# A two-layer mixture-of-experts trunk: nine weight slots in one ring, 64-row score products, and the next layer's input weights requested last

**Profile.** The page is one execution under the profiler, slowest core; times in us unless marked ns, Lnnn a source line. Parts: engine busy times, 40 slices in busy tenths (PEclk is TensorE's granted clock), DMA queues, the critical chain, the costliest instruction groups (busy, mean ns, idle before and its releaser), DMA issues.

```text
span 1566.9 us, 22639 instructions
## 1 busy us (share of the span) xinstructions
PE 1455.3 (93%) x8683; PEld 811.5 (52%) x8683; DVE 625.3 (40%) x1257; ACT 327.2 (21%) x681; POOL 192.0 (12%) x257
## 2 busy tenths in 40 slices
PE   6999999599999999999889899995999999999897
PEld 5644654455555555554445676453555554555453
DVE  4488331433333333333324455124333333333333
ACT  1230420012112112111211365100211211211120
POOL 2424200100010010000003400001001001000100
PEclk9999999799999999999999999997999999999999
DMA  8210341588999999999900240527699999999994
GB/s 317 88 47 0 112 188 54 230 328 364 420 420 419 420 420 419 421 419 420 403 16 1 85 136 1 215 93 283 275 420 420 420 419 421 420 420 421 420 421 185
DMA packets 82151, 446.70 MB, mean 285 GB/s; under 512 B 20338, under 2 KB 21394, under 8 KB 32944
## 3 DMA queue, kind: packets, MB, share of 16 engines
q1 hardware_dynamic: 76976, 437.54, 68.5%
q0 software_dynamic: 5120, 8.41, 1.5%
HBM read 448.01 MB, written 6.29 MB: 290 GB/s over the span
## 4 chain that ended last, share of the span: by engine, by line
PE 87%; DVE 5%; issue 3%; POOL 2%; ACT 1%; DMA 1%; SPq 0%; DVEq 0%; POOLq 0%; ACTq 0%
PE ps L1366 29%; PE ps L1424 15%; PE ps L1113 13%; PE ps L1388 10%; PE ps L1190 5%; PE ps L1126 4%; PE ps L1343 2%; PE ps L1149 2%; PE ps L1136 2%; DVE x_res L998 2%; PE ps L1376 1%; PE ps L1103 1%; PE ps L1308 1%; POOL head_ss L445 1%; POOL ring L459 1%
## 5 line engine op out<-in xcount | busy, mean ns | idle before, releaser
L1366 PE MATMUL ps<-ring,buf 128*64 128x256 f32 x3904 | 451.6, 384 | 1.7 <-DVE buf L972 1.7
L1366 PEld LDWEIGHTS ps<-ring,buf 128*64 128x64 f32 x3904 | 282.1, 138 | 155.6 <-issue 32.6
L1424 PE MATMUL ps<-ring,buf 128*64 128x512 f32 x1024 | 228.5, 599 | 27.7 <-issue 27.5
L1113 PE MATMUL ps<-w_mix,buf 128*128 128x512 f32 (+3 forms) x704 | 248.2, 513 | 0.0
L1388 PE MATMUL ps<-buf 128*128 128x512 bf16 x768 | 191.2, 386 | 9.7 <-DVE x_res L998 6.0
L1113 PEld LDWEIGHTS ps<-w_mix,buf 128*128 128x128 f32 x704 | 133.8, 192 | 108.9 <-issue 91.2
L998 DVE TENSOR_TENSOR x_res<-x_res,ps 128x512 f32<-128x512 f32 x256 | 170.8, 687 | 40.7 <-PE ps L1388 39.8
L1424 PEld LDWEIGHTS ps<-ring,buf 128*64 128x64 f32 x1024 | 79.9, 138 | 154.0 <-issue 152.5
L982 DVE TENSOR_TENSOR buf<-buf,ps 128x256 f32<-128x256 f32 x64 | 27.0, 421 | 318.4 <-PE ps L1366 318.4
L1388 PEld LDWEIGHTS ps<-buf 128*128 128x128 bf16 x768 | 60.8, 98 | 122.8 <-DVE x_res L998 47.3
L1012 DVE SCALAR_TENSOR_TENSOR buf<-ps,gate_now,buf 128x512 f32<-128x512 f32 x64 | 48.0, 751 | 161.4 <-ACT buf L705 161.4
(11 more groups left out here) (153 smaller groups left out, 1089.1 us busy)
## 6 DMA issues: line engine op xcount, KB each, us to landing
ring<-in_w_down_dram SPq DMA_DIRECT2D x64, 2048.0 KB, 18.4
ring<-in_w_up_dram SPq DMA_DIRECT2D x62, 2048.0 KB, 24.8
ring<-in_w_gate_dram SPq DMA_DIRECT2D x60, 2048.0 KB, 23.4
w_mix<-in_w_out_dram SPq DMA_DIRECT2D x2, 4096.0 KB, 13.7
w_mix<-in_w_gate_dram SPq DMA_DIRECT2D x4, 2048.0 KB, 13.0
ring<-in_w_in_dram SPq DMA_DIRECT2D x1, 6144.0 KB, 27.0
w_mix<-in_w_in_dram SPq DMA_DIRECT2D x3, 2048.0 KB, 26.5
xn_dram<-buf SPq DMA_DIRECT2D x8, 512.0 KB, 2.6
```

Source lines behind the costliest of these rows:

```text
L1113: last = T.matmul(out, src[:, c, cols], w[:, c, lo:hi], start=c == 0, stop=c == CHUNKS - 1)
L1366: last = T.matmul(ps[CAP * hf:CAP * hf + CAP, 1 + part, 0:256], x_c, w[:, c, 256 * hf:256 * hf + 256], start=c == 0, stop=c == CHUNKS - 1)
L1424: last = T.matmul(ps[CAP * u:CAP * u + CAP, 4 + hf, :], h_c, w[u][:, c, 512 * hf:512 * hf + 512], start=c == 0, stop=c == 3)
```

**Timings so far.**

- median of 3 runs: 1568.91 us (1568.69 to 1569.51)
- the profiled execution: 1568.69 us, its span 1566.9 us
- granted TensorE clock over the span: 0.979 of full
- TensorE busy: 1455.3 us (93%)
- VectorE, ScalarE, GpSimd busy: 625.3, 327.2, 192.0 us
- read from HBM: 448.01 MB, mean of all traffic 290 GB/s

**Computes.**

```python
for layer in range(2):
    if layer % 2 == 0: x = even_mixer(x, ...)   # conv + attention of 8 heads over 128 keys picked by 4 index heads
    else:              x = odd_mixer(x, ...)    # 16 query heads, 4 key heads, dilated windows
    x = moe_sublayer(x, ...)                    # 32 experts, 2 per token

rel = relu(einsum('bqhd,bsd->bqhs', iqb, ikf) * IDX_DIM ** -0.5)          # index heads, d = 64
logits = einsum('bqhd,bqjd->bqhj', qb, ks) * hd ** -0.5                   # attention heads, d = 64
h = silu(xb @ w_gate[e]) * (xb @ w_up[e]);  y = h @ w_down[e]             # expert e: three matrices of 2 MB
```

**Patch.** The ring becomes nine slots: slots 0 to 5 in `ring`, 6 to 8 in `w_mix`, and part r of a pass always goes to slot r mod 9. Part p (from 9 on) is requested when p - 8 parts are done. Nine slots and six parts repeat after three pairs, so the loops over pairs have three pairs in one body and four turns in place of one pair in a body and thirteen turns. The next layer's input weights are requested behind the last part, with a wait for 90 parts done written out. Passes after the first (taken only when an expert has more than 64 tokens; no run here takes them) keep six slots. The keys are stored once; score products of head u take the 64 partitions of head u of queries and keys, so `zero_halves`, its semaphore and the second copy in `keys_out` are gone.

```diff
-AHEAD = 3
+SLOTS, IN_RING = 9, 6
@@ buffers
-        kT0 = part(scratch, 10640, 1, 2, TOKENS)
+        kT0 = part(scratch, 10640, 1, TOKENS)
-        idx_kT = part(scratch, 3072, 1, 2, TOKENS)
+        idx_kT = part(scratch, 3072, 1, TOKENS)
-        kT1 = part(scratch, 4096, DIL_KV, 2, TOKENS)
+        kT1 = part(scratch, 4096, DIL_KV, TOKENS)
+        def slot(k, j):
+            n = D_EXPERT if j < 2 else D_MODEL
+            place = ring[:, k, :] if k < IN_RING else w_mix[:, 4096 * (k - IN_RING):4096 * (k - IN_RING + 1)]
+            return place.rearrange("p (c n) -> p c n", n=n)
@@ SyncE, moe
-                steps(3, 0)
+                def again(part, pair, q):
+                    sp.wait_ge(s.parts_done, part - SLOTS + 1)
+                    load(l, q, 2 * pair + ORDER[part % 6][0], ORDER[part % 6][1])
+                for part in range(SLOTS, 18):
+                    again(part, part // 6, part % SLOTS)
+                with sp.Fori(1, 5) as i:
+                    for r in range(18):
+                        sp.wait_ge(s.parts_done, 18 * i + (r - SLOTS + 1))
+                        load(l, r % SLOTS, 2 * (3 * i + r // 6) + ORDER[r % 6][0], ORDER[r % 6][1])
+                for part in range(90, 96):
+                    again(part, part // 6, part % SLOTS)
                 if l == 0:
+                    sp.wait_ge(s.parts_done, 90)
                     load_w_in1()
                     head_gains(1)
@@ ScalarE, keys_out
-                A.activation(kT[0:HEAD, :, 0, cols], src[0:HEAD], ACT.Copy)
-                return A.activation(kT[HEAD:, :, 1, cols], src[HEAD:], ACT.Copy)
+                return A.activation(kT[:, :, PARTS * t:PARTS * t + PARTS], src.rearrange("p (c n) -> p c n", n=PARTS), ACT.Copy)
@@ VectorE
-                zero_halves(m, idx_kT, kT0)
-                zero_halves(m, kT1)
@@ TensorE, attention (the index heads' products likewise)
-                            T.matmul(ps[:, 2 * (n % 2) + u, 0:PARTS * (t + 1)], qT[:, pair, PARTS * t:PARTS * t + PARTS],
-                                     kT[:, kv_of(2 * pair), u, 0:PARTS * (t + 1)], start=True, stop=True).then_inc(m.s_ps, 1)
+                            rows = slice(HEAD * u, HEAD * u + HEAD)
+                            T.matmul(ps[:, 2 * (n % 2) + u, 0:PARTS * (t + 1)], qT[rows, pair, PARTS * t:PARTS * t + PARTS],
+                                     kT[rows, kv_of(2 * pair), 0:PARTS * (t + 1)], start=True, stop=True).then_inc(m.s_ps, 1)
@@ TensorE, moe
+                        experts(0, Place(SLOTS, 0, 0), first_of=b)
+                        experts(1, Place(SLOTS, 1, 0, second=True))
+                        experts(2, Place(SLOTS, 2, 0))
+                        with pe.Fori(1, 5) as i:
+                            for n in range(3):
+                                experts(3 * i + n, Place(SLOTS, n, 2 * i))
+                        experts(last_i, Place(SLOTS, 0, 10), next_x=False)
```

More of the change, by code:

```diff
@@ L3 @@
 from contextlib import ExitStack
+from dataclasses import dataclass
 TOKENS, D_MODEL, PARTS = 512, 1024, 128
@@ L34 @@
 NOWHERE = 8192.0
+@dataclass
+class Place:
+    slots: int
+    nth: int
+    before: object
+    second: bool = False
 CONST_WIDTHS = dict(ident=128, ones=128, before=128, iota_slot=128, iota_token=128, iota_expert=32, iota_group=4,
@@ L344, in load_w_out, with load @@
                 sp.dma_start(w_out, a[f"w_out_{l}"].rearrange("(c p) n -> p c n", p=PARTS)).then_inc(M[l].w_out_in, 16)
[L346 to L350, removed]
+            def load(l, k, e, j):
+                sp.dma_start(in_runs(slot(k, j), j), expert_weights(l, e)[j]).then_inc(L[l].weights_in[k], 16)
             def moe(l):
@@ L374, in moe, with steps @@
                 sp.wait_ge(M[l].out_over, M[l].base["out_over"] + 1)
[L375 to L388, removed]
-                steps(3, 0)
+                for q, (u, j) in enumerate(ORDER[:SLOTS - IN_RING]):
+                    load(l, IN_RING + q, 2 + u, j)
+                def again(part, pair, q):
[9 more added lines that the diff above has]
+                    again(part, part // 6, part % SLOTS)
                 if l == 0:
+                    sp.wait_ge(s.parts_done, 90)
                     load_w_in1()
                     head_gains(1)
+                def steps(b):
+                    with sp.Fori(0, N_EXPERTS // 2) as i:
+                        for q, (u, j) in enumerate(ORDER):
+                            sp.wait_ge(s.parts_done, (b * (N_EXPERTS // 2) + i - 1) * 6 + q + 1)
+                            load(l, q, 2 * i + u, j)
                 sp.wait_ge(s.count_done, 1)
@@ L397, in moe @@
                         with sp.If(most > b * CAP):
-                            steps(0, b)
+                            steps(b)
             def load_w_in1():
@@ L1344, in transpose_rows, with weights @@
                     last.then_inc(s.x_transposed, 1)
-                def weights(pair, u, part, place):
-                    q, j = ORDER.index((u, part)), 3 * u + part
-                    if q < AHEAD and place == SECOND:
-                        pe.wait_ge(s.ahead_in[q], 16)
-                        return ahead(q)
-                    loads = pair if q < AHEAD and place == LATER else pair + 1
-                    pe.wait_ge(s.weights_in[j], loads * 16)
-                    return ring_part(j)
+                def weights(u, part, place):
+                    r = 6 * place.nth + ORDER.index((u, part))
+                    pe.wait_ge(s.weights_in[r % place.slots], (place.before + r // place.slots + 1) * 16)
+                    return slot(r % place.slots, part)
                 def hidden(pair, u, part, place):
-                    w = weights(pair, u, part, place)
+                    w = weights(u, part, place)
                     if part == 0:
@@ L1397, in experts @@
                     if first_of is None:
-                        gated(pair - 1, 0, range(TILES), place == SECOND)
+                        gated(pair - 1, 0, range(TILES), place.second)
                     else:
@@ L1411, in experts @@
                     if first_of is None:
-                        gated(pair - 1, 1, range(TILES // 2), place == SECOND)
+                        gated(pair - 1, 1, range(TILES // 2), place.second)
                     transpose_h(pair, 1)
                     if first_of is None:
-                        gated(pair - 1, 1, range(TILES // 2, TILES), place == SECOND)
+                        gated(pair - 1, 1, range(TILES // 2, TILES), place.second)
                     if next_x:
                         transpose_rows(pair + 1, 0, arrived + 16)
-                    w = [weights(pair, u, 2, place) for u in range(2)]
+                    w = [weights(u, 2, place) for u in range(2)]
                     pe.wait_ge(s.hT_done, 2 * pair + 2)
```

44 lines of the change are left out of this document (16 added, 28 removed).

**Predicted.** The prediction took the weights' transfer to bound the late experts and TensorE to bound attention. It summed 1568.7 - 22.9 - 17 - 2 - 4.0 - 0.6 = 1522 us, range 1511 to 1551.

**Outcome.** The kernel now needs 2.5% less time.

The changed kernel takes **1528.24 us** (median of 4 runs, 1526.55 to 1532.22) beside 1569.21 us (4 runs, 1568.69 to 1569.76) for the kernel before on the same chip: ratio 0.9745, 95% interval 0.9726 to 0.9765. The forecast was 1522 us, range 1511 to 1551.

The account below looks back on a forecast made before the run.

Parts of the forecast that it names:

- nine slots: Experts, both layers: earlier requests for parts 15 to 17 take back lost transfer time; -22.9 us, bounds -17 and -29.7.
- input weights last: Request for the next layer's input weights leaves at the same count, behind the same transfers; 0 us.
- score products on 64 rows: Attention: two heads run side by side, less one shape change per pair; -17 us, bounds -19.6 and +8.2.
- index heads: Index heads: twelve products side by side, the last four waiting for ScalarE; -2 us, bounds 0 and -3.9.
- fills and keys copied once: Layer 1 before attention: two fills leave the chain, -4.0 us, and one of two key copies goes, -0.6 us.
- the DMA share of 1.01: Sign in the experts: DMA share stays at 1.01 from pair 0's down products on, in both layers.
- the request within 5 us: Sign in the experts: SyncE's queue shows a request within 5 us after pair 0's down products.
- the pitch of 28.88 us until pair 12: Sign in the experts: down products keep a pitch of 28.88 us until pair 12 or 13.
- The instruction memory: Rival, expert loop: three-pair body is fetched anew, TensorE stalls at jumps; 1556 us (chance 0.08) or 1597 us (0.04).
- that it fits: Reading of the skill: the new loop body, about 1170 instructions, fits TensorE's instruction memory of 2048 instructions.
- None at tile 0: Attention, tile 0: no saving, since the steps are as short as the change of shape.
- a pause that lowers TensorE's clock: Example of things not seen, nowhere placed in the kernel; chance 0.02 for all such things together.

Follow-up runs that it names:

- e5_late: Changed kernel, but parts 15, 16 and 17 are requested at 10, 11 and 12 parts done, as before the change; 1550.15 us, ratio 0.9901.
- e1_ring: Changed kernel with only its nine weight slots; 128-row score products, keys stored twice and fills are back; 1549.58 us, ratio 0.9873.
- e6_warm: e3_tile0 plus five TensorE products that nothing reads, in the wait just ahead of layer 1's attention; 1525.14 us, ratio 0.971.
- e3_tile0: Changed kernel, but tile 0's score products take 128 rows, with keys held twice for the first 128 tokens only; 1524.64 us, ratio 0.9715.
- e7_warm64: Changed kernel plus five products that nothing reads ahead of layer 1's attention, 64-row score products in every tile; 1530.36 us, ratio 0.9757.

**Why the prediction was right, and where not.**

By its own steps, on the profiled executions, with the spans' difference of 39.1 us:

| step | predicted | measured |
|---|---|---|
| nine slots | -22.9 | -11.9 and -10.9 = -22.8 |
| input weights last | 0 | 0 |
| score products on 64 rows | -17 | -2.8 and -7.8 = -10.5 |
| index heads | -2 | -1.4 |
| fills and keys copied once | -4.6 | 127.30 - 122.83 = -4.5 |

The measured terms: experts 448.61 to 436.72 and 447.89 to 436.96; attention 46.59 to 43.82 and 91.56 to 83.81; index heads 7.74 to 6.35; the last row from the last down products of layer 0 to the first score product of layer 1. They add up to 39.2 us; the other stages differ by up to 0.5 us each and cancel.

*Nine slots.* Right in place, mechanism and size: the DMA share of 1.01, the request within 5 us and the pitch of 28.88 us until pair 12 are all there, with 7.0 us of waits for down matrices left. e5_late shows that the three early requests are what it hangs on, and e1_ring that it needs nothing else of the change.

*Input weights last.* The table of waits has no wait of TensorE at the projections of layer 1 that read them, before or after, so these weights are not late.

*The instruction memory.* The rival fell: the pitch is 28.88 us across the loop's jumps, to 0.01 us, with 45 packets of instructions in place of 36. The trace has none of these packets from 470 to 740 us and none from 1220 to 1490 us, while the loop jumps back: after its first turn the body of three pairs is not fetched anew. Of the two readings in the prediction, that it fits is the one borne out.

*Score products.* **This is the step that failed, and by its size.** The two heads do run side by side, and a pair at tile 3 takes 3.11 us where 3.1 was forecast. By tiles, both layers together, each tile counted in the profiled execution from its first score product to the next tile's (the last to the last product that spreads reciprocals):

| tile | forecast | before | after | measured | e6_warm less before |
|---|---|---|---|---|---|
| 0 | 0 | 16.70 | 20.08 | +3.38 | -0.43 |
| 1 | -3.1 | 26.37 | 26.53 | +0.16 | -1.94 |
| 2 | -5.8 | 36.69 | 31.08 | -5.61 | -5.49 |
| 3 | -8.3 | 58.40 | 49.95 | -8.45 | -8.46 |

Tiles 2 and 3 gave what was forecast, tiles 0 and 1 did not. "None at tile 0" was wrong: there a pair went from 1.41 to 1.97 us in layer 1, and in layer 0 the lower clock reached into tile 1. I had weighed the shape change against the shorter product and had taken the clock for given: the windows on which the forecast rests all lie past the start of attention and show 1.00. With tile 0 on 128 rows and the clock up (e6_warm) attention is 41.39 + 80.45 = 121.8 us in place of 138.15, -16.3 us where the changed kernel has **-10.5** and the forecast -17. So 5.8 us of the shortfall go with the clock, nearly all at tile 0 (3.8) and at tile 1 of layer 0 (2.1). About 1 us of the -16.3 is not a gain of the products, since the kernel before entered layer 1's attention at the lower clock and e6_warm does not; e3_tile0, which enters it low too, has -15.3. A second error is smaller: at full clock tile 1 gave 0.16 us per pair (1.9 in all) where I had put 0.26, and no run isolates why.

I had named a pause that lowers TensorE's clock among the unseen things, at 0.02 together with all others. That was too little, and it was not a pause alone: entered at full clock after the five products (e7_warm64), the 64-row products lost it again. No other term hides this error. It and the index heads make up nearly all of the 7.4 us by which the profiled execution (1529.59 us) lies above the forecast.

*Index heads and small terms.* 0.6 us less gain than forecast at the index heads, within the bounds. From the norm's last products to the tables it is 1.29 us (817.24 - 815.95) in place of 5.76 (837.52 - 831.76), so the fills gave 4.5 us where 4.0 was forecast, for a gap of 0.5 us beside them went as well. The idle time of TensorE just before the first score product of layer 1, where the copy of the last keys stood, fell from 1.33 to 0.78 us, the 0.6 us of the forecast. The whole stretch between the last down products and attention scatters by some 4 us among kernels that are alike there (120.2 to 124.5 us in the ten without these fills, 125.8 to 127.3 us in the three with them), so the 4.5 us of the table by itself would be weak evidence.

The Trainium skill, "TensorE: Matmul & The Clock Gate" (Part 3, Packing small matmuls), has products in different row groups running concurrently. The trace agrees: four records of 64 x 512 take 1.06 us where four of 128 x 512 took 1.82.

**What to carry to other kernels.**

When a stage is bound by transfers, look at its start: a stretch in which the DMA share is below its full value is lost for good. Requesting three parts earlier was worth 22 us here (e5_late beside the changed kernel), while nine slots without it were worth nothing. When products get shorter or fewer, read the granted clock of the stretch and not the busy share alone, above all after a pause: at tile 0 half the clock cost 3.4 us, more than the smaller products saved there. Waits of TensorE that lie ahead of work on the path can be filled with products that nothing reads: in the routing that gave 6.8 us, ahead of attention alone nothing that the medians can tell.

**What was not expected of the hardware.**

- Products with half the rows left the clock lower. With 64-row score products at tile 0 TensorE was at 1.2 GHz for 17.1 us around the start of layer 1's attention, 12.0 of them within it, and with 128-row ones for 10.2 us, 5.4 within it (e3_tile0), its busy time reading 5.00 of 5.00 us in both; entered at 2.4 GHz, the one fell again for 10.2 us and the other did not.
- Twice as many of them held the clock in layer 0 and not in layer 1, entered low or high (17.1 and 10.2 us at 0.5). No run here tells why.
- Fifteen products of 128 x 512 in the waits of the routing gave back 3.5 us in layer 0 and 2.6 us in layer 1, and in the kernel before 3.2 and 2.2 us.
